# The dense down-projection by token halves, and the next layer's latent projections and Fourier units ahead of the context's keys

**Trace summary.** One profiled execution on the slowest core, in us unless ns is written; L12 is line 12 of the kernel. 1 busy time (PEld: TensorE's weight loads), 2 busy tenths in 40 slices (PEclk: granted clock), 3 DMA queues, 4 the chain that ended last, 5 costly groups with the idle time before them and its releaser, 6 DMA issues.

```text
span 2340.9 us, 33187 instructions
## 1 busy us (share of the span) xinstructions
PE 2088.0 (89%) x13045; PEld 1428.4 (61%) x13045; DVE 956.9 (41%) x1462; ACT 735.4 (31%) x1021; POOL 623.7 (27%) x352
## 2 busy tenths in 40 slices
PE   6988889993999999688889669999999999999886
PEld 3454467782877778555477545666665666566664
DVE  2244431247122345634422654333443333445445
ACT  2035532133122233214523232223232223234442
POOL 0012322153022212302323503333222333233331
PEclk8999999995999999899989779999999999999997
DMA  7210115440245422121156348999986999989994
GB/s 269 94 41 21 35 53 181 144 162 18 90 158 184 135 94 95 47 63 37 37 171 236 102 180 324 393 402 421 384 343 273 394 408 415 385 355 377 421 420 166
DMA packets 151423, 499.12 MB, mean 213 GB/s; under 512 B 8268, under 2 KB 71884, under 8 KB 108132
## 3 DMA queue, kind: packets, MB, share of 16 engines
q1 hardware_dynamic: 151268, 496.96, 55.7%
HBM read 495.88 MB, written 1.05 MB: 212 GB/s over the span
## 4 chain that ended last, share of the span: by engine, by line
PE 72%; DVE 9%; issue 8%; POOL 6%; DMA 3%; ACT 2%; SPq 0%; DVEq 0%; POOLq 0%; ACTq 0%
PE psum L822 69%; POOL w_lo L2520 3%; POOL reg_p L2488 1%; PE psum L1052 1%; DVE stat L2059 1%; DVE x_res L1942 1%; DVE reg_q L2052 1%; DVE stat L1892 1%; POOL w_lo L2454 1%; DVE stat L1893 1%; ACT w_hi L1529 0%; DMA e_ring<-in_experts 0%; DMA ring<-in_w_in 0%; DMA ring<-in_w_ao 0%; DMA ring<-in_w_out 0%
## 5 line engine op out<-in xcount | busy, mean ns | idle before, releaser
L2520 POOL TENSOR_TENSOR w_lo<-e_ring,w_hi 128x512 fp32r<-128x512 f32 x92 | 216.5, 2355 | 505.8 <-PE psum L822 334.7
L2454 POOL TENSOR_TENSOR w_lo<-ring,w_hi 128x512 fp32r<-128x512 f32 (+1 forms) x74 | 172.9, 2337 | 544.4 <-ACT w_hi L1529 544.3
L822 PE MATMUL psum<-e_ring,reg_q 128*32 128x128 f32 (+3 forms) x4272 | 304.4, 333 | 12.1 <-DVE reg_q L2371 3.3
L1902 DVE TENSOR_TENSOR w_lo<-ring,w_hi 128x1536 fp32r<-128x1536 f32 (+1 forms) x74 | 127.0, 1719 | 368.7 <-ACT w_hi L1529 368.6
L1529 ACT ACTIVATE w_hi<-ring 128x2048 fp32r<-128x2048 f32 (+1 forms) x74 | 133.0, 1798 | 393.6 <-PE psum L822 107.1
L822 PEld LDWEIGHTS psum<-e_ring,reg_q 128*32 128x32 f32 (+1 forms) x4272 | 182.9, 120 | 117.8 <-issue 65.5
L1902 DVE TENSOR_TENSOR w_lo<-e_ring,w_hi 128x1536 fp32r<-128x1536 f32 x92 | 171.7, 1870 | 161.3 <-PE psum L822 137.3
L1806 ACT ACTIVATE w_hi<-e_ring 128x2048 fp32r<-128x2048 f32 x92 | 175.5, 1912 | 175.0 <-DMA e_ring<-in_experts 173.4
L822 PE MATMUL psum<-h_hi,w_hi 128*128 128x512 f32 x352 | 140.3, 399 | 6.1 <-issue 6.1
L822 PE MATMUL psum<-reg_q 96*128 96x512 f32 (+4 forms) x300 | 127.2, 551 | 18.9 <-ACT reg_v L1662 10.1
L822 PE MATMUL psum<-e_more,reg_q 128*64 128x256 f32 (+3 forms) x1328 | 140.4, 401 | 0.0
(11 more groups left out here) (298 smaller groups left out, 3790.6 us busy)
## 6 DMA issues: line engine op xcount, KB each, us to landing
e_ring<-in_experts SPq DMA_DIRECT2D x240, 1024.0 KB, 9.9
e_more<-in_experts SPq DMA_DIRECT2D x96, 1024.0 KB, 9.4
ring<-in_w_mod SPq DMA_DIRECT2D x48, 1024.0 KB, 7.9
ring<-in_w_in SPq DMA_DIRECT2D x22, 1024.0 KB, 5.3
ring<-in_w_ff_gate SPq DMA_DIRECT2D x11, 1024.0 KB, 5.4
ring<-in_w_ff_up SPq DMA_DIRECT2D x11, 1024.0 KB, 5.4
ring<-in_w_ff_down SPq DMA_DIRECT2D x10, 1024.0 KB, 5.0
ring<-in_w_ao SPq DMA_DIRECT2D x8, 1024.0 KB, 5.2
```

Of the source, the lines that this page charges most:

```text
L822: ins = pe.matmul(o, lhs, rhs, start=start, stop=stop, **kw)
L1902: return dve.tensor_tensor(dst, src, hi.bitcast(F32), ALU.subtract)
L2454: pool.tensor_tensor(w_lo[:, n % SLOTS, a:size], ring[:, n % SLOTS, a:size], w_hi[:, q % HIS, a:size].bitcast(F32), ALU.subtract).then_inc ...
L2520: pool.tensor_tensor(lo_slot[slot][:, LO_DVE:SLOT], e_slot[slot][:, LO_DVE:SLOT], w_hi[:, (n_split + t) % HIS, LO_DVE:SLOT].bitcast(F32), ...
```

**Starting point.**

- time, median of 3 runs: 2350.14 us (2348.68 to 2350.9)
- profiled execution: time, span: 2343.02 us, 2340.9 us
- mean granted TensorE clock: 0.946
- TensorE matmul busy: 2088.0 us, 89%
- VectorE, ScalarE, GpSimd busy: 956.9, 735.4, 623.7 us
- TensorE busy in 911 to 980 us, granted clock: 59.57 of 69.00 us, 0.95
- TensorE busy in 980 to 1035 us, granted clock: 41.05 of 55.00 us, 0.78
- TensorE busy in 1035 to 1080 us, granted clock: 37.70 of 45.00 us, 0.96

**Task.**

```python
f_x = channel_mixer(ln_modulate(x, sh2x, sc2x), l)          # layer 0: (silu(h@wg) * (h@wu)) @ wd, wd 2816x1024
x = ln_affine(ALPHA * x + gt2x * f_x, ln2_g[l], ln2_b[l])
f_c = channel_mixer(ln_modulate(ctx, sh2c, sc2c), l)
ctx = ln_affine(ALPHA * ctx + gt2c * f_c, ln2_g[l], ln2_b[l])
# layer 1:
h_x = ln_modulate(x, sh1x, sc1x)
h_c = ln_modulate(ctx, sh1c, sc1c)
proj_x = h_x @ w_in[l]                                      # q latent 256, kv 128 + 32, Fourier 512, gates 2048
kv_c = h_c @ w_in[l][:, OFF_KV:OFF_F]
kn_x, kr_x, v_x = mla_keys(proj_x[..., OFF_KV:OFF_F], g_kv[l], w_uk[l], w_uv[l], rope)
kn_c, kr_c, v_c = mla_keys(kv_c, g_kv[l], w_uk[l], w_uv[l], None)
four = fourier_mix(proj_x[..., OFF_F:OFF_G])                # real part of a 2-D DFT
```

**Change tried.** The down-projection goes by token halves, latents first; each half streams the whole of w_down, so it has 24 chunks in place of 12, each with half the matmuls. The latents' LayerNorm and transposes are spread over the context half. After that half TensorE computes the latents' query and Fourier projections, two Fourier units and the context's transposes, then the keys (latents and context together) and the other two Fourier units. In all four-tile and two-tile LayerNorms before the experts, the weights and the bias move from GpSimd into two VectorE operations. The high and low parts of the activations are made one chunk group at a time, in one operation each.

```diff
-        rows(("in", l, 0), w_in, KD, 0, Q_LORA)
-        rows(("in", l, 1), w_in, KD, OFF_KV, KV_LORA + ROPE)
-        rows(("in", l, 2), w_in, KD, OFF_F, 2 * FC)
-        rows(("in", l, 3), w_in, KD, OFF_F + 2 * FC, 2 * FC)
+        in_cols = ((0, Q_LORA), (OFF_KV, KV_LORA + ROPE), (OFF_F, 2 * FC), (OFF_F + 2 * FC, 2 * FC))
+        for ch in IN_ORDER[l]:
+            rows(("in", l, ch), w_in, KD, *in_cols[ch])
...
             down = w["w_ff_down"][0].rearrange("(f p) n -> p f n", p=P)
-            for dh in range(2):
+            for half in (1, 0):
                 for fg, n in DOWN:
-                    chunks.append((("fd", dh, fg), [(0, (n, 512), down[:, fg:fg + n, dh * 512:(dh + 1) * 512])]))
+                    for dh in range(2):
+                        chunks.append((("fd", half, fg, dh), [(0, (n, 512), down[:, fg:fg + n, dh * 512:(dh + 1) * 512])]))
...
+IN_ORDER = ((0, 1, 2, 3), (0, 2, 3, 1))
...
-        a_hi = over("a_hi", [P, 2, 4, NTOK], at_ht)
-        a_lo = over("a_lo", [P, 2, 4, NTOK], at_a)
+        a_hi = over("a_hi", [P, 2, 4, SEQ], at_a)
+        a_lo = over("a_lo", [P, 2, 4, SEQ], at_a + 4 * 2 * 4 * SEQ)
...
+        def z_at(use, t):
+            return (z_sb if use == 2 and t < 2 else z_of[use])[:, t % 2, :]
+
+        def xn_at(use, t):
+            return (xn if use == 2 and t < 2 else xn_of[use])[:, t % 2, :]
+
+        def ff_bank(t, dh):
+            return (4 if t >= 2 else 0) + 2 * (t % 2) + dh
...
+            def project_latents():
+
+                pe.wait_ge(ht_act, tiles_before[2] + 2)
+                pe.wait_ge(ht_dve, tiles_before[2] + 2)
+                for i in range(6):
+                    ch, c0 = (0, 2, 3)[i // 2], i % 2 * P
+                    v = slot_view(arrived(("in", 1, ch)), 0, (KD, 256))
+                    if i >= 2:
+                        pe.wait_ge(in_act, 3 + i - 1)
+                    for k in range(KD):
+                        last = k == KD - 1
+                        mm(psum[:, 4 + i % 2, CTX:NTOK], v[:, k, c0:c0 + P], h_t[:, k, CTX:NTOK],
+                           start=(k == 0), stop=last, sig=in_mm if last else None,
+                           free=slot_free if last and i % 2 else None)
+
+            def project_keys():
+
+                pe.wait_ge(ht_act, tiles_before[3])
+                pe.wait_ge(ht_dve, tiles_before[3])
+                v = slot_view(arrived(("in", 1, 1)), 0, (KD, KV_LORA + ROPE))
+                for i, (c0, part0, m) in enumerate(((0, 0, P), (P, 64, ROPE))):
+                    pe.wait_ge(f1_act, 8 + 1 + i)
+                    for k in range(KD):
+                        last = k == KD - 1
+                        mm(psum[part0:part0 + m, i, :], v[:, k, c0:c0 + m], h_t[:, k, :], start=(k == 0), stop=last,
+                           sig=in_mm if last else None, free=slot_free if last and i else None)
...
+            def fourier_and_keys():
+
+                pe.wait_ge(in_act, 3 + 6)
+                pe.wait_ge(z_scaled, norms_before[2] + TT)
+                first(1, 0)
+                first(1, 1)
+                second(1, 0)
+                turn_tile(2, 2, 0)
+                second(1, 1)
+                turn_tile(2, 3, 1)
+                query_norm(1)
+                project_keys()
+                pe.wait_ge(in_act, 10)
+                key_norm(1)
+                first(1, 2)
+                key_turn(1)
+                first(1, 3)
+                second(1, 2)
+                second(1, 3)
...
-                for dh in range(2):
+                for hx, half in enumerate((1, 0)):
                     for i, (fg, n) in enumerate(DOWN):
-                        v = split_chunk(("fd", dh, fg), (n, 512))
-                        b = fd_buffer(dh, i)
-                        order = [(f, t) for f in range(fg, fg + n) for t in range(TT)]
-                        if i == len(DOWN) - 1:
-                            order = [(f, t) for t in range(TT) for f in range(fg, fg + n)]
-                        if i == 0 and dh == 0:
+                        g = len(DOWN) * hx + i
+                        if g == 0:
                             pe.wait_ge(mod_done, mod_at[(1, 5)] + 1)
-                        for f, t in order:
-                            pe.wait_ge(as_hi, dh * FT + f + 1)
-                            pe.wait_ge(as_lo, dh * FT + f + 1)
-                            cols = slice(t * P, (t + 1) * P)
-                            mm3(psum[:, (4 if dh == 0 else 0) + t, :],
-                                (a_hi[:, b, f - fg, cols], a_lo[:, b, f - fg, cols]), [x[:, f - fg, :] for x in v],
-                                start=(f == 0), stop=(f == FT - 1), sig=fd_mm if f == FT - 1 else None,
-                                free=w_used if (f, t) == order[-1] else None)
+                        pe.wait_ge(as_hi, g + 1)
+                        pe.wait_ge(as_lo, g + 1)
+                        for dh in range(2):
+                            v = split_chunk(("fd", half, fg, dh), (n, 512))
+                            order = [(f, t) for f in range(n) for t in range(2)]
+                            if i == len(DOWN) - 1:
+                                order = [(f, t) for t in range(2) for f in range(n)]
+                            for f, t in order:
+                                end = fg + f == FT - 1
+                                cols = slice(t * P, (t + 1) * P)
+                                mm3(psum[:, ff_bank(2 * half + t, dh), :],
+                                    (a_hi[:, g % 2, f, cols], a_lo[:, g % 2, f, cols]), [x[:, f, :] for x in v],
+                                    start=(fg + f == 0), stop=end, sig=fd_mm if end else None,
+                                    free=w_used if (f, t) == order[-1] else None)
+                            if half == 0 and i == 4:
+                                turn_tile(2, dh, 2 + dh)
...
+                    n = stats_before[2] + 4
+                    std(n)
+                    for i in range(6):
+                        act.wait_ge(in_mm, 8 + i + 1)
+                        if i < 2:
+                            latent(1, i, 4 + i)
+                        else:
+                            act.activation(u_t[:, i - 2, CTX:NTOK], psum[:, 4 + i % 2, CTX:NTOK], ACT.Copy)\
+                               .then_inc(in_act, 1)
+                            if i < 5:
+                                std(n + i - 1)
+                    fourier_copy(1, 0)
+                    fourier_copy(1, 1)
+                    modulate(1, 1, 0, tiles_before[2] + 2)
+                    modulate(1, 1, 1, tiles_before[2] + 3)
+                    root(1, 0)
+                    act.wait_ge(in_mm, 8 + 7)
+                    latent(1, 2, 0)
+                    root(1, 1)
+                    fourier_copy(1, 2)
+                    fourier_copy(1, 3)
...
+                    q_down = q_ffn + FT
+
+                    def down_hi(g):
+
+                        fg, n = DOWN[g % len(DOWN)]
+                        c0 = SEQ if g < len(DOWN) else 0
+                        if g >= 2:
+                            act.wait_ge(w_used, q_down + 2 * (g - 1))
+                        act.wait_ge(fa_done, fg + n)
+                        act.activation(a_hi[:, g % 2, 0:n, :], a_t[:, fg:fg + n, c0:c0 + SEQ], ACT.Copy).then_inc(as_hi, 1)
+
+                    act.wait_ge(fu_mm, FT)
+                    down_hi(0)
+                    for g in range(2 * len(DOWN)):
+                        for q in (q_down + 2 * g, q_down + 2 * g + 1):
                             if q + 2 < q_end:
                                 split_hi(q + 2)
-                            q += 1
-                    norm_chain(2)
+                        if g + 1 < 2 * len(DOWN):
+                            down_hi(g + 1)
+                        i = g - len(DOWN)
+                        n = stats_before[2]
+                        if i in (1, 2):
+                            std(n + i - 1)
+                        elif i == 3:
+                            std(n + 2)
+                            std(n + 3)
+                        elif i in (4, 5):
+                            modulate(1, 1, i - 2, tiles_before[2] + i - 4)
...
+            def norm_a(use, t, i, n):
+
+                src, k = x_res[:, t, :], norms_before[use] + i
+                z = z_at(use, t)
+                dve.bn_stats(bn[:, 0, :], src[:, 0:512])
+                link(dve.bn_stats(bn[:, 1, :], src[:, 512:1024]))
+                dve.bn_aggr(ln_mv[:, n % 4, :], bn).then_inc(var_ready, 1)
+                dve.wait_ge(var_ready, n + 1)
+                if i == 0:
+                    dve.wait_ge(ln_in, 32 * use)
+                dve.scalar_tensor_tensor(out=z, in0=src, scalar=ln_mv[:, n % 4, 0:1], in1=ln_rows[:, 0, :],
+                                         op0=ALU.subtract, op1=ALU.mult).then_inc(z_scaled, 1)
+                dve.wait_ge(std_ready, n + 1)
```

(268 more changed lines are left out.)

15 lines of the change are left out of this document (1 added, 14 removed).

**Outcome.** The kernel needs nearly the same time, 0.32% less.

The kernel takes 2341.79 us (median of 7 runs, 2338.81 to 2343.54) against 2350.14 us before (7 runs): a ratio of 0.9968, 95% interval 0.9958 to 0.9977, so about 0.3% faster; the medians differ by 8.35 us.

What follows compares the result with a forecast made beforehand. The prediction took the tensor engine to be idle for lack of normalised tokens where the change acts. Terms: 31.5 - 12.5 + 2, about 21 us saved, giving 2329 us, 8 in 10 between 2316 and 2341.

Steps and rivals of the forecast that it cites:

- The gap: Between the dense down-projection and attention: 88.65 us falls to 57 us, 31.5 us less, as latent projections run during context LayerNorm.
- Fourier units and transposes: Between the latents' projections and the keys, ahead of attention: Fourier units, transposes and modulation take some 12.5 us.
- the key norm with what follows it: Just before attention, after the keys: key norm, reciprocal and rotary copies take 10 us.
- LayerNorm weights on VectorE: LayerNorm weights moved from GpSimd: two-tile layer-1 norm's tail about 2 us shorter, four-tile norm left even.
- What the down-projection loses: In the down-projection: 12 to 13 us lost because the split chain must fit in one half-size chunk at group boundaries.
- Boundaries between full groups: In the down-projection: about 0.2 us lost at each of eight group boundaries.
- The activations' low part: Last link of the down-projection's chain from a chunk's end, after the high and low weight splits: 1.71 us.
- Boundaries behind the two-row groups: In the down-projection: 3 us lost at the first two-row group, about 5 us where the second half begins.
- LayerNorm between the splits: In the down-projection: LayerNorm work on VectorE between the splits may delay three groups by about 1 us each.
- The case for a slower kernel: Down-projection: all 24 half-size chunks wait 1.5 us, 36 us in all, giving about 2354 us; chance of slower 0.06.

**Why the prediction was right in its direction and too large.**

The main cause of the outcome: the change gained 32.9 us in the gap ahead of attention (88.65 to 55.74 us) and gave 23.3 us back in the down-projection (125.51 to 148.81 us). Of these, 14.2 us come from one point of order: ScalarE and VectorE make the next group's activations behind both weight splits of a group, and the second split can only begin when a chunk of half the former length is done. With the activations moved between the two splits, and nothing else changed, the stage took 134.65 us and the kernel 2326.8 us.

- **The gap.** The prediction put the stretch between the down-projection and attention at 57 us, from 88.65. It is 55.74. The latents' projections start at once, the clock no longer falls there (granted 1.00, 0.81 before), and the context's LayerNorm hides behind them. That is the mechanism that was forecast. The sum came out closer than its parts: Fourier units and transposes took 8.8 us where 12.5 were counted, and the key norm with what follows it 11.6 where 10 were. With the latents' norm put behind the down-projection instead, the kernel took 2351.2 us, as much as before, so the halves without the interleaving gain nothing.
- **LayerNorm weights on VectorE.** For moving the weights from GpSimd to VectorE 2 us were predicted, all in the two-tile norm. From the output projection's end to the next stage's first matmul, layer 0's four-tile norm took 47.61 us before (530.93 to 578.54) and 45.97 after (528.14 to 574.11), the two-tile norm 19.79 (1322.32 to 1342.11) and 19.47 (1311.76 to 1331.23): 1.6 and 0.3 us. The sum was right by luck, its parts the other way about: the four-tile norm, said to stay even, brought nearly all. While GpSimd ran the weights, an operation of VectorE's residual of 512 elements took 2.1 to 2.3 us instead of 0.7, and that is gone.
- **What the down-projection loses.** This is the step that failed: predicted 12.5 us, measured 23.3. The mechanism was named, the chain from a chunk's end through the splits to the activations' low part, but its terms were too small, and two were left out. TensorE's idle time in the stage grew by 16.2 us (3.6 to 19.8) and its busy time by 7.1 (121.87 to 129.00).
  - Boundaries between full groups: predicted 0.2 us at eight, measured 0.7 at six and 1.12 at one, 5.3 in all. The activations' low part was counted with 1.71 us, from an operation of half the size, and takes 2.31 beside GpSimd.
  - Boundaries behind the two-row groups: predicted 3 and 5 us, measured 4.17 and 5.94.
  - Half-speed matmuls behind these two long gaps were not in the sum. For a while they start 0.43 us apart instead of 0.23: the groups of 48 behind the gaps took 12.65 and 12.80 us where undisturbed ones took 11.15, 3.2 us together. (Those at the start of the stage are in both kernels: granted 0.77 in their first 7.3 us.)
  - LayerNorm between the splits: predicted about 3 us, three groups delayed by 1 us each; with it moved out the stage is 3.4 us shorter. The size was right, the way it comes about was not: one boundary is 0.4 us longer, the latents' transposes wait 1.94 us, and their own 2.3 us of TensorE, which the sum did not have, lie in this stage now.
- **The case for a slower kernel.** The prediction's strongest case against itself, 1.5 us of waiting at each of the 24 chunks, did not come. Gaps stand at the boundaries of groups, every second chunk, since there the activations are needed too.

By stages the account is 32.9 + 1.9 - 23.3, or 11.5 us gained, and the medians show 8.35. The difference lies within what the other stages vary. From attention to the router the changed code took 283.5 us in two traces and 288.7 and 289.1 in two others, with TensorE's busy time going with the granted clock (228.0 us at 0.93, 235.1 at 0.90). The experts took 998.8 and 1006.5 us in two traces of the kernel before, 1006.0 to 1009.6 with the changed code. Up to the output projection's end the traces took 530.9 and 536.8 us before and 528.1 to 529.9 after. Whether a part of this belongs to the change stays open. So does the rest of the loss: with the better order the stage is still 9.1 us longer than before. The transposes (2.8 us of work, a wait of 3.20 us), two gaps of about 1 us and half-speed matmuls are seen there, but no run took them apart.

**What to carry to other kernels.**

When a stream is cut into smaller pieces, compare the whole chain from the end of one piece to the start of the next with the length of the new piece, in the order in which each engine issues its work. What does not depend on the piece that just ended (here the next group's activations) belongs ahead of what does. Count an odd, short piece as a boundary of its own, and add the slow clock behind a long gap to the gap (here 1.5 to 1.7 us behind gaps of 4.17 and 5.94 us).

**What the runs showed of the hardware.**

- A long gap in TensorE's stream cost more than itself. Behind those of 4.17 and 5.94 us the granted clock of the next group was 0.87 and 0.86 and its 48 matmuls took 1.5 and 1.7 us longer, with starts 0.43 us apart (852.54 to 852.97), the level of 1.2 GHz. At the start of the down-projection the same shows behind 3.21 us of idle before and 2.48 us after. The group behind a 0.69 us gap ran at 1.00 (864.20 to 876.04), and so did the matmuls behind the 1.94 us wait (974.97 to 986.40). For the level of 1.2 GHz the Trainium skill, "TensorE: Matmul & The Clock Gate", section "Wait — 56ns, not 53.3ns?", gives 426.7 ns between starts of 512 columns; the trace agrees, with 0.43 us.
- VectorE's subtraction of 1024 elements ended 1.08 us after GpSimd's (864.79 and 863.71) although it is listed as starting 1.23 us before that, and took 1.21 us when GpSimd was idle: it seems to have waited for GpSimd's to end. One boundary earlier it ended 1.08 us after GpSimd's too (851.44 and 850.36). The Trainium skill, "SBUF — State Buffer", section "Who interferes with whom", says that a VectorE instruction with two SBUF inputs contends with a GpSimd instruction that reads SBUF, and that the port pair they share is an exclusive lock; by that rule the operation would end at about 864.9 (863.71 and 1.21 us more, an estimate), close to the 864.79 measured. No run here took GpSimd's share away at this place.
